# Choice of experts per tile in the output stage, and first row lists, gathers and held copy in the routing stage

## The edit

For tiles up to the last but one, the choice of experts (score plus bias, the eight largest, their indices, one-hot rows, gates) is made in the output stage, three tiles behind on VectorE; ScalarE takes the sigmoid there instead of a copy. The routing stage makes that of the last tile. Its destinations come before the pass tables, and a new signal (tabled) starts the copy of the tables. The products of shared tiles 1 and 2 are made by VectorE instead of GpSimd, behind the pass tables. The lists, the gathers of the first two passes, the first transpose and the first held copy are moved from the start of the expert stage to the end of the routing stage. The place of the ranks on TensorE is unchanged.

```diff
+class Choice:
+
+
+    BIAS, MX8, IX8, IXF, GATE, SUM = 0, 64, 144, 224, 284, 344
+
+    def __init__(self, m):
+        self.m = m
+        self.slab = m.mx.rearrange("p (k t n) -> p k t n", k=KT, n=P)
+
+    def small(self, at, n):
+        return self.m.kv[:, at:at + n]
+
+    def score(self, t):
+        return self.slab[:, 3, t, 0:NE]
+
+    def biased(self, t):
+        return self.slab[:, 3, t, NE:2 * NE]
+
+    def mask(self, t):
+        return self.slab[:, 3, t, NE:NE + NE // 2].bitcast(BF16)
+
+    def place(self, tiles):
+        return self.slab[:, 4, 0:tiles, 0:NE]
+
+    def gates(self, n):
+        return self.small(self.GATE, n)
+
+    def of_tile(self, v, t):
+
+        m, slab = self.m, self.slab
+        pairs = lambda k: slab[:, k:k + TOPK // 2, t, :].rearrange("p k (h e) -> p k h e", h=2)
+        over = lambda row: row.unsqueeze(1).unsqueeze(1).broadcast_to([P, TOPK // 2, 2, NE])
+        mx8, ix8 = self.small(self.MX8 + 8 * t, 8), self.small(self.IX8 + 8 * t, 8).bitcast(U32)
+        ixf, gate = self.small(self.IXF + TOPK * t, TOPK), self.small(self.GATE + TOPK * t, TOPK)
+        total = self.small(self.SUM + t, 1)
+        v.tensor_tensor(self.biased(t), self.score(t), self.small(self.BIAS, NE), ALU.add)
+        v.drain()
+        v.max(mx8, self.biased(t))
+        v.drain()
+        v.max_index(ix8, mx8, self.biased(t))
+        v.drain()
+        v.tensor_copy(ixf, ix8[:, 0:TOPK])
+        v.drain()
+        v.tensor_tensor(pairs(0), over(m.iota_e[:, :]),
+                        ixf.rearrange("p (k h) -> p k h", h=2).unsqueeze(3).broadcast_to([P, TOPK // 2, 2, NE]), ALU.is_equal)
+        v.drain()
+        both = slab[:, 4, t, :]
+        v.tensor_tensor(both, slab[:, 0, t, :], slab[:, 1, t, :], ALU.add)
+        v.tensor_tensor(pairs(5), pairs(0), over(self.score(t)), ALU.mult)
+        v.drain()
+        v.tensor_tensor(both, both, slab[:, 2, t, :], ALU.add)
+        v.tensor_reduce(gate.rearrange("p (k h) -> p k h", h=2), pairs(5), AX.X, ALU.add)
+        v.drain()
+        mask = v.tensor_tensor(self.mask(t), both[:, 0:NE], both[:, NE:2 * NE], ALU.add)
+        v.tensor_reduce(total, gate, AX.X, ALU.add)
+        v.drain()
+        v.tensor_scalar(total, total, 1e-20, None, ALU.add)
+        v.drain()
+        v.reciprocal(total, total)
+        v.drain()
+        v.tensor_scalar(gate, gate, total, None, ALU.mult)
+        v.drain()
+        return mask
...
                 act.wait_ge(self.logit, u + 1)
-                a.copy(m.logits[:, u, :], self.logit_bank(u)).then_inc(self.logit_out, 1)
+                a.activation(m.choice.score(u), self.logit_bank(u), ACT.Sigmoid).then_inc(self.logit_out, 1)
...
-        dve.wait_ge(self.mods, 96)
+        dve.wait_ge(self.mods, 112)
         for t in range(n + 1):
+            if t >= 3:
+                dve.wait_ge(self.logit_out, t - 2)
+                m.choice.of_tile(v, t - 3)
...
+        dve.wait_ge(self.logit_out, n - 1)
+        m.choice.of_tile(v, n - 2)
...
-    ON_POOL = 3
+    ON_POOL = 1
...
-        sp.wait_ge(self.placed, 1)
+        sp.wait_ge(self.tabled, 1)
...
+        self.experts.first_rows(pool)
...
-        mask = m.mx[:, self.MASKB:self.MASKB + n * NE // 2].bitcast(BF16)
         pe.wait_ge(self.mask, 1)
         for t in range(n + 1):
             out = m.ps[:, 6 * BANK + t * NE:6 * BANK + (t + 1) * NE]
             for u in range(min(t + 1, n)):
-                last = te.matmul(out, m.before[:, :] if u == t else m.ones[:, :], mask[:, u * NE:(u + 1) * NE],
+                last = te.matmul(out, m.before[:, :] if u == t else m.ones[:, :], m.choice.mask(u),
                                  start=(u == 0), stop=(u == min(t, n - 1)))
...
-            y = m.bc[:, (t % 2) * D:(t % 2 + 1) * D]
+            y = m.bc[:, 3 * D:4 * D] if t % 2 else m.st[:, 0:D]
...
         h_out(n - 1)
+        act.wait_ge(self.regs_in, 16)
+        self.experts.hold(act, 0, 0)
         y_out(n - 1)
...
+        c = m.choice
+        c.of_tile(v, n - 1).then_inc(self.mask, 1)
...
+        v.tensor_tensor(c.place(n),
                         m.ps[:, 6 * BANK:6 * BANK + n * NE].rearrange("p (t e) -> p t e", e=NE),
                         along(pstart, 1, [P, n, NE]), ALU.add)
         dve.drain()
-        self.pass_tables(dve, pad, pend, filled, incl)
-        picked(mx(self.SEL, n * NE), self.GK)
+        pairs = lambda k: c.slab[:, k, 0:n, :].rearrange("p t (h e) -> p t h e", h=2)
+        for k in range(TOPK // 2):
+            v.tensor_tensor(pairs(5 + k), pairs(k), c.place(n).unsqueeze(2).broadcast_to([P, n, 2, NE]), ALU.mult)
+        dve.drain()
+        at = self.gt(self.GK, N).rearrange("p (t k) -> p t k", k=TOPK)
+        for k in range(TOPK // 2):
+            v.tensor_reduce(at[:, :, 2 * k:2 * k + 2], pairs(5 + k), AX.X, ALU.add)
+        dve.drain()
         dest, row, blk = self.gt(self.DK, N).bitcast(I32), self.gt(self.DROW, N), self.gt(self.DBLK, N).bitcast(I32)
         v.tensor_copy(dest, self.gt(self.GK, N))
         dve.drain()
@@ -1638,10 +1663,13 @@
         v.tensor_scalar(row, row, float(1 - P * TABLE), None, ALU.mult)
         dve.drain()
         v.scalar_tensor_tensor(dest, self.gt(self.GK, N), float(TABLE), row, ALU.mult, ALU.add).then_inc(self.placed, 1)
...
+        self.pass_tables(dve, pad, pend, filled, incl)
         for t in range(self.ON_POOL, n):
             dve.wait_ge(self.silu_done, 2 * t + 2)
             dve.wait_ge(self.h_t, t)
             self.multiply(v, t).then_inc(self.h_made, 1)
+        dve.wait_ge(self.table, 16)
+        self.experts.first_lists(dve)
...
+    def fetch(self, pool, b, parity):
+        m, g = self.m, self.nc.gpsimd
+        h2 = m.h2.rearrange("t (a n) -> (t a) n", a=4)
+        pool.wait_ge(self.index, b + 1)
+        if not isinstance(b, int) or b >= 2:
+            pool.wait_ge(self.x_t, b - 1)
+        settle(pool, self.pool_settled)
+        for c in range(4):
+            at = 5 * parity + c
+            g.indirect_dma_start(out=self.rows(parity)[:, c * 256:(c + 1) * 256], out_offset=None, in_=h2,
+                                 in_offset=bass.IndirectOffsetOnAxis(ap=m.index[:, at:at + 1], axis=0),
+                                 bounds_check=4 * TOK - 1, oob_is_err=False).then_inc(self.xl[parity], 16)
+
+    def first_rows(self, pool):
+        self.fetch(pool, 0, 0)
+        self.fetch(pool, 1, 1)
...
+    def hold(self, act, b, parity):
+        m, a = self.m, self.nc.scalar
+        rank = self.rank(act, 1, b)
+        self.loaded(act, rank, self.w_gu, 32)
+        halves = lambda w: w.rearrange("p (h k n) -> p k h n", h=2, k=2)
+        ring, held = halves(m.arena[:, ds(self.at(rank), 2 * KT * DE)]), halves(self.held(parity))
+        for k in range(2):
+            a.copy(held[:, k], ring[:, k]).then_inc(self.held_gu, 1)
...
+    def turn_rows(self, dve, b, parity):
+        dve.wait_ge(self.xl[parity], 32 * (b - parity) + 64)
+        self.nc.vector.transpose(self.rows_t(parity).rearrange("p (k c j) -> p c k j", k=KT, c=4),
+                                 self.rows(parity).rearrange("p (c i k) -> p c k i", c=4, k=KT)).then_inc(self.x_t, 1)
+
+    def next_index(self, b, parity):
+        m = self.m
+        self.nc.vector.tensor_copy(m.index[:, 5 * parity:5 * parity + 5],
+                                   m.rows_of[:, ds(b, 1), :].rearrange("p b c -> p (b c)")).then_inc(self.index, 1)
...
+    def first_lists(self, dve):
         m, v = self.m, self.nc.vector
 
-        def turn_rows(b, parity):
-
-            dve.wait_ge(self.xl[parity], 32 * (b - parity) + 64)
-            v.transpose(self.rows_t(parity).rearrange("p (k c j) -> p c k j", k=KT, c=4),
-                        self.rows(parity).rearrange("p (c i k) -> p c k i", c=4, k=KT)).then_inc(self.x_t, 1)
-
         def lists(blocks):
-
             for a in range(4):
                 for c in range(4):
                     v.tensor_scalar(m.rows_of[32 * a:32 * a + 32, blocks, c], m.slots[32 * c:32 * c + 32, blocks, 0],
                                     2, a, ALU.logical_shift_left, ALU.bitwise_or)
 
-        def index(b, parity):
-
-            v.tensor_copy(m.index[:, 5 * parity:5 * parity + 5],
-                          m.rows_of[:, ds(b, 1), :].rearrange("p b c -> p (b c)")).then_inc(self.index, 1)
+        v.memset(m.rows_of[:, 0:4, 4:5], 0)
+        lists(slice(0, 4))
+        dve.drain()
+        self.next_index(0, 0)
+        self.next_index(1, 1)
+        v.tensor_copy(m.rows_of[0:UNIT, 4:TABLE, 4], m.slots[0:UNIT, 0:TABLE - 4, 0])
+        v.tensor_scalar(m.rows_of[UNIT:P, 4:TABLE, 4], m.slots[UNIT:P, 0:TABLE - 4, 0], HALF_Y, None, ALU.add)
+        lists(slice(4, TABLE))
+        dve.drain()
+        self.turn_rows(dve, 0, 0)
```

More of the change, by code:

```diff
@@ L86, in __init__ @@
         self.rstd = sb("rstd", [P, NT])
-        self.logits = self.kv[:, 0:NT * NE].rearrange("p (t e) -> p t e", e=NE)
+        self.choice = Choice(self)
         self.slots = sb("slots", [P, TABLE, 2], I32)
@@ L814, in sync @@
```

(63 more changed lines are left out.)

## The computation

```python
def routed_experts(xf, idx, gates, w1, w3, w2):
    n, d = xf.shape
    nk = n * TOP_K
    flat_e = idx.reshape(-1)
    flat_g = gates.reshape(-1)
    flat_tok = jnp.arange(nk, dtype=jnp.int32) // TOP_K
    order = jnp.argsort(flat_e)
    sorted_e = flat_e[order]
    counts = jax.ops.segment_sum(jnp.ones((nk,), jnp.int32), flat_e, num_segments=N_EXPERTS)
    padded = (counts + EXPERT_BLOCK - 1) // EXPERT_BLOCK * EXPERT_BLOCK
    pend = jnp.cumsum(padded)
    pstart = pend - padded
    start = jnp.cumsum(counts) - counts
    dest = pstart[sorted_e] + jnp.arange(nk, dtype=jnp.int32) - start[sorted_e]
    n_blocks = (nk + N_EXPERTS * (EXPERT_BLOCK - 1) + EXPERT_BLOCK - 1) // EXPERT_BLOCK
    p_rows = n_blocks * EXPERT_BLOCK
    row_tok = jnp.full((p_rows,), n, jnp.int32).at[dest].set(flat_tok[order])
    row_gate = jnp.zeros((p_rows,), xf.dtype).at[dest].set(flat_g[order])
    block_start = jnp.arange(n_blocks, dtype=jnp.int32) * EXPERT_BLOCK
    block_e = jnp.minimum(jnp.searchsorted(pend, block_start, side="right"), N_EXPERTS - 1)
    x_pad = jnp.concatenate([xf, jnp.zeros((1, d), xf.dtype)], axis=0)

    def block_fn(args):
        tok, e, g = args
        xb = x_pad[tok]
        return swiglu(xb, w1[e], w3[e], w2[e]) * g[:, None]

    yb = lax.map(block_fn, (row_tok.reshape(n_blocks, EXPERT_BLOCK), block_e,
                            row_gate.reshape(n_blocks, EXPERT_BLOCK)))
    y = jax.ops.segment_sum(yb.reshape(p_rows, d), row_tok, num_segments=n + 1)
    return y[:n]

def moe(xf, router_w, router_b, w1, w3, w2, sw1, sw3, sw2):
    scores = jax.nn.sigmoid((xf @ router_w).astype(jnp.float32))
    _, idx = lax.top_k(scores + router_b.astype(jnp.float32), TOP_K)
    g = jnp.take_along_axis(scores, idx, axis=-1)
    g = g / (jnp.sum(g, axis=-1, keepdims=True) + 1e-20) * ROUTED_SCALE
    return routed_experts(xf, idx, g.astype(xf.dtype), w1, w3, w2) + swiglu(xf, sw1, sw3, sw2)
...
        x = x + gt1 * y
        h2 = modulate(rms_norm(x, norm2_g[l]), sh2, sc2)
        moe_args = (router_w[l], router_b[l], exp_w_gate[l], exp_w_up[l], exp_w_down[l],
                    sh_w_gate[l], sh_w_up[l], sh_w_down[l])
```

## The kernel as it stood

| | us |
|---|---|
| median of 3 (lowest, highest) | 3210.76 (3208.18, 3220.78) |
| the profiled execution, its own time | 3224.86 |
| its span in the profile | 3223.1 |
| TensorE busy | 2833.8 (88%) |
| VectorE, ScalarE, GpSimd busy | 1100.7, 1153.1, 999.7 |
| output stage's last tiles to routing, layer 0: 515 to 648 us, TensorE busy | 127.85 of 133 |
| layer 0, 775 to 800 us: TensorE busy, granted clock | 5.46 of 25, 0.53 |
| layer 0, 672 to 775 us: TensorE busy, granted clock | 97.62 of 103, 1.00 |

### Profiler output for the unedited kernel

How to read it: one execution, slowest core, us unless ns; L and a number is a source line. 1 busy time by engine, 2 the same in 40 slices (tenths; PEclk the granted TensorE clock), 3 DMA queues, 4 the chain that set the end, 5 groups by cost and what they waited for, 6 DMA issues and landing times. The chain is left out here.

```text
span 3223.1 us, 43905 instructions
## 1 busy us (share of the span) xinstructions
PE 2833.8 (88%) x12303; PEld 1229.3 (38%) x12304; DVE 1100.7 (34%) x1615; ACT 1153.1 (36%) x1310; POOL 999.7 (31%) x936
## 2 busy tenths in 40 slices
PE   4699989996999999999938998779897999999990
PEld 0345544442333333333315544435442333333330
DVE  0321213341333333233325724543423333333334
ACT  0211101111555655455521003541114555545550
POOL 0000000036555555445510000000055555544453
PEclk7799999998999999999969999889898999999995
DMA  8430246525888998999656002004156899999975
GB/s 326 170 137 1 116 163 226 210 82 199 311 297 298 307 316 285 374 370 320 177 204 220 13 0 56 1 12 165 61 209 218 296 364 362 367 382 361 362 251 223
DMA packets 150030, 710.08 MB, mean 220 GB/s; under 512 B 37998, under 2 KB 39306, under 8 KB 95428
## 3 DMA queue, kind: packets, MB, share of 16 engines
q1 hardware_dynamic: 92020, 559.93, 43.8%
q0 software_dynamic: 55344, 139.78, 17.1%
q10 hardware_dynamic: 2592, 9.44, 0.8%
HBM read 623.08 MB, written 121.52 MB: 231 GB/s over the span
## 5 line engine op out<-in xcount | busy, mean ns | idle before, releaser
L1876 PE MATMUL ps<-arena,bc 128*64 x2224 | 987.6, 597 | 59.0 <-DVE bc L1970 46.9
L1877 PE MATMUL ps<-ht,bc 128*64 128x512 f32 x2224 | 987.8, 597 | 0.0
L1840 POOL DMA_INDIRECT bc<-h,kv x580 | 587.4, 1013 | 207.3 <-issue 179.1
L1947 ACT COPY ht<-arena 128x2048 f32 x282 | 521.8, 1897 | 172.0 <-issue 107.6
L1876 PEld LDWEIGHTS ps<-arena,bc 128*64 128x64 f32 x2224 | 295.6, 138 | 621.5 <-issue 618.9
L1876 PE MATMUL ps<-arena,st 128*64 x1112 | 511.2, 603 | 23.3 <-issue 15.8
L1877 PE MATMUL ps<-ht,st 128*64 128x512 f32 x1112 | 511.2, 603 | 0.0
L1970 DVE STREAM_TRANSPOSE bc<-bc 128x1024 f32<-128x1024 f32 x141 | 290.4, 2059 | 33.5 <-DMA bc<-h,kv 33.3
L1877 PEld LDWEIGHTS ps<-ht,bc 128*64 128x64 f32 x2224 | 295.6, 138 | 0.0
L1876 PEld LDWEIGHTS ps<-arena,st 128*64 128x64 f32 x1112 | 154.5, 139 | 344.4 <-issue 344.4
L1939 ACT COPY ht<-arena 128x2048 f32 x139 | 264.3, 1901 | 35.8 <-DMA arena<-exp_w_down 31.3
(11 more groups left out here) (251 smaller groups left out, 2806.6 us busy)
## 6 DMA issues: line engine op xcount, KB each, us to landing
arena<-exp_w_gate SPq DMA_DIRECT2D x128, 1024.0 KB, 9.3
arena<-exp_w_up SPq DMA_DIRECT2D x128, 1024.0 KB, 17.3
arena<-exp_w_down SPq DMA_DIRECT2D x128, 1024.0 KB, 18.3
arena<-ada_w SPq DMA_DIRECT2D x8, 3072.0 KB, 18.2
arena<-ada_w POOLq DMA_DIRECT2D x24, 1024.0 KB, 8.5
arena<-y SPq DMA_DIRECT2D x36, 512.0 KB, 7.6
xres<-st SPq DMA_DIRECT2D x28, 512.0 KB, 3.8
y<-gt SPq DMA_DIRECT2D x20, 512.0 KB, 5.6
```

The costliest lines, as they stand in the source:

```text
L1840: g.indirect_dma_start(out=self.rows(parity)[:, c * 256:(c + 1) * 256], out_offset=None, in_=h2, in_offset=bass.IndirectOffsetOnAxis(ap=m. ...
L1876: te.matmul(out[0:UNIT], lhs[:, 0:UNIT], first, start=start, stop=stop)
L1877: return te.matmul(out[UNIT:P], lhs[:, UNIT:P], second, start=start, stop=stop)
L1947: a.copy(held[:, k], ring[:, k]).then_inc(self.held_gu, 1)
```

## A guess before measuring

The prediction took a chain of routing, list stores, lists, gathers and first expert pass as the bound, TensorE handing on any shift. Layer 0 +7 (lists +4, gathers +3) and layer 1 about +1 gave +8: 3218 us, range 3204 to 3232.

## On the chip

Change in run time: +0.62%.

The changed kernel takes 3235.38 us, median of 10 runs (3231.14 to 3241.97), the kernel before 3217.35 us beside it (3208.18 to 3222.6): ratio 1.0062, 95% interval 1.0048 to 1.0075, some 18 us slower. The range ended at 3232 us.

A forecast was written before the change was run, and what follows sets the result against it.

The forecast's parts named there:

- +8 forecast: Whole kernel: sum of +7 us in layer 0 and about +1 us in layer 1.
- the end is set by a chain and not by busy time: Around the change: routing on VectorE, list stores on GpSimd, lists, gathers, first expert pass set the end.
- the choice in the output stage is free: Output stage: one tile's choice takes about 4.6 us, within VectorE's wait of 8.74 us per tile.
- the ranks (the counts of tokens within experts) keep the destinations back: Routing, layer 0: ranks counted in TensorE's second shared tile, so destinations can't start before about 681.5 us.
- the list stores were foreseen some 2.5 us sooner: Routing, layer 0: list stores start only some 2.5 us sooner, by table work now following the destinations.
- TensorE stalls 17 us and delays the lists by 4 us: Layer 0: shared tile 1's product waits on VectorE until about 698.5 us; lists start near 785.5 instead of 781.40 us.
- +3 for the gathers of the second pass: End of routing: eight gathers must be issued before the stage may end; +3 us in each layer.
- +7 forecast: Layer 0: lists +4 and second-pass gathers +3 us, first pass at about 801.5 us.
- +1 was forecast: Layer 1: list stores end last and give back some 2 us, gathers take 3: about +1 us.
- The strongest way to the other side: Before experts: TensorE's shorter idle keeps its clock up, second pass starts at once; 3 to 6 us back per layer, 3203 us.

## Looking back

### Why the prediction was wrong

**The main cause, measured.** The change put eight gathers and GpSimd's drain ahead of the point where all engines meet. The lists of rows start where they had before (780.90 against 781.40 us in layer 0), and the first expert pass comes 9.4 us later. From the start of the lists to the first expert pass it takes 23.0 and 21.9 us (layers 0 and 1) instead of 13.1 and 13.0. In layer 0 the eighth gather is over at 795.1 us, GpSimd's drain at 800.7, the meeting at 801.8, the first matmul at 803.9; all other engines were ready by 794.3. With lists, gathers and held copy (ScalarE's first copy of weights) put back at the start of the expert stage beside products on GpSimd again, the kernel took 12.1 us less (3215.85 against 3227.98 us with the products alone put back; 6.8 and 6.7 us in the two layers). With four of the eight gathers moved back and the last store put ahead of the held copy, the ratio to the kernel before fell from 1.0062 to 1.0037; up to 2.7 us of that came from a higher clock in layer 0's second pass.

**It is not the only cause.** With the lists, gathers and held copy put back and the products left on VectorE, the kernel was slower still (3239.35 us, ratio 1.0088): TensorE's shared expert ends late (788.9 instead of 772.4 us), and everything behind it waits. With the products put back and the gathers left ahead of the meeting the ratio was 1.0047, with both put back 1.0004. So each of the two moves costs time, and each hides part of the other.

**Sum by parts**, in the timelines, layers 0 and 1, in one order of the parts: earlier destinations and table work -5.0 and -2.1 us (only these and the choice per tile kept, against the second profile of the kernel before), lists, gathers and held copy moved +6.8 and +6.7, the products moved to VectorE +7.5 and +2.8 on top of it. That is +9.3 and +7.4 us. In the other order the products come first with +20.1 and +12.4, and the moved gathers give back 5.8 and 2.9. With 2.8 us for layer 1's second pass at the lower clock the sum is 19.5 us, and 18.0 us were measured. Part of that agreement is luck: the two profiles of the kernel before differ by 13.5 us in span.

**The base.** The forecast added 8 us to 3210.76 us, the kernel before in its first three runs; beside the result that kernel took 3217.35. So of the 17 us between 3218 and 3235.38 some 7 lie in the base, and 10 in the change (+8 forecast, +18 measured).

**That the end is set by a chain and not by busy time: right.** TensorE's busy time is 2832.7 us after and 2833.8 before.

**That the choice in the output stage is free: right.** It was put at 4.6 us a tile and takes 4.6 (2312.61 to 2317.18 us is one tile of layer 1), inside an idle time of 8.74 us of which 3.16 are left. Added to the kernel before and not used, it gave 0.9999 of its time (0.9987 to 1.001). ScalarE now changes its table twice a tile, which the prediction did not name: VectorE waits 1.36 instead of 0.27 us for the square root. With lists, gathers, held copy and products all put back, the output stages are 1.4 and 1.7 us longer than before by the trace, about the size of their spread.

**That the ranks (the counts of tokens within experts) keep the destinations back: right.** They wait for TensorE's second shared tile: VectorE sat idle for 19.5 us with the choice made, and the destinations came 4.5 us sooner, where the list stores were foreseen some 2.5 us sooner.

**That TensorE stalls 17 us and delays the lists by 4 us: the stall right, the delay wrong.** It stalled 16.9 us, but ran at the lower clock for only 1.2 us' worth behind it (8.27 instead of 7.03 us for sixteen matmuls), so the last product came at 780.55 and not at 784.5 us, and the lists at 780.9 and not at 785.5. With the products alone put back on GpSimd the lists started 7.4 us sooner in the stage than in the changed kernel (117.4 against 124.8 us from its start). So the stall takes away what the earlier destinations and the moved lists had won, and does not put the lists behind where they had been.

**The step that failed: the price of the gathers ahead of the meeting.** The forecast put "+3 for the gathers of the second pass", as if the meeting followed the eighth gather at once, in each layer. The mechanism was right, its size was not: the term is 9.9 us in layer 0 and 8.9 in layer 1, since GpSimd's drain lasts 5.6 us past the last gather (4.6 in layer 1), and the meeting and the pass's own start are 3.2 us more, which before were over while the rows came: in layer 0 the first pass started 1.1 us before the eighth gather was over, and now starts 8.8 us behind it. There the lists, forecast 4 us late and in fact 0.5 us early, made up for most of that error (+7 forecast, +9.3 measured), which is luck; in layer 1, where the lists were forecast rightly to come sooner, +1 was forecast and +4.0 to +7.4 measured, by the first and the second profile of the kernel before. The drain was in the trace of the kernel before, where it too ended last: at 780.2 us (759.9 + 20.2), 5.0 us behind the last list store.

```profile
774.25 0.97 POOL L1466 DMA_INDIRECT slot_table<-gt  x1 [0.30 <-issue]
```

```profile
L117 POOLq DRAIN  x2: 41/10134/20227, 759.9 to 780.3; - x2
```

**The strongest way to the other side: did not come.** It had TensorE's shorter idle stretch keep the clock up and the second pass start at once. The stretch was 15.0 instead of 22.1 us, and its first matmul took 1.11 us again; the second pass of layer 0 came 13.5 us behind the first, as before (13.6). In layer 1 the clock took 2.8 us more instead. The way's own sum was off as well: 3 to 6 us back in each layer from 3218 give 3206 to 3212 us, not 3203.

**What stays open.** Why the second pass of layer 1 is granted 1.2 GHz in the changed kernel and 2.4 in the one before. Where only the choice per tile and the earlier destinations are kept, routing gains 7 us in two layers and the kernel gains nothing (1.0004): 3 us in the output stages and 2.8 in that second pass make up most of it, by profiles of single executions, in which stages that no edit touches differ by more (the attention stage of layer 1 took 197 to 205 us). Runs to settle that were not made.

### What to carry to other kernels

Work moved ahead of a meeting of all engines isn't overlapped with what follows it: price it by the chain from its last transfer through the drain and the meeting to the first instruction behind. When an engine takes over a small operation that another engine waits for, look at what stands before it in its own order: here 0.4 us of products stood behind 16 us of table work and stopped TensorE for 17 us. Read the drains at a stage's end in the trace beforehand, for they are not in the busy times.

### What the runs showed of the hardware

- GpSimd's drain lasts past its indirect DMAs. In layer 0 it ended 5.6 us behind the last of eight gathers, 5.2 behind the last of four (788.80 + 1.01 to 795.1) and 5.0 behind the last of sixty list stores; in layer 1 it was 4.6, 4.3 and 4.0. It isn't the landing alone: with four gathers VectorE, which waits for all four, began to transpose the rows at 791.73 us, and the drain ended 3.4 us later.
- A change of ScalarE's table took 1.28 us and the square root stood right behind it. Timeline of ScalarE after, layer 1:

```profile
2307.54 0.19 ACT L915 ACTIVATION_READ_ACCUMULATOR arena<-st 128x1 f32 x1
2307.74 1.28 ACT L918 ACT_TABLE_LOAD   x1
2309.03 0.20 ACT L918 ACTIVATE rstd<-rstd 128x1 f32<-128x1 f32 x1
```

  The Trainium skill, "ScalarE: Activation LUTs", section "What ACT_TABLE_LOAD costs", gives about 1283 ns for the load, and the trace agrees (1.28 us); it adds a drain of about 1380 ns to every switch, and here there is none; by its sum of 2.66 us the switch would have held VectorE longer than the 1.36 us it did.
- The same gap of 2 us on TensorE is followed by a matmul of 0.64 us in the kernel before and of 1.11 us in the changed one (layer 1, second pass).
